# A fused two-layer transformer trunk on eight cores: value products in two pairs of PSUM banks in turn, side work in the free pair, unread products in grouped attention, packed rope parts, and joined stage seams

## Chip, cores and metric

The kernel runs on the 8 cores of one Trainium2 chip (two dies of four cores). Each core computes one element of the batch, with no exchange between cores. The metric is the device time in microseconds (us) of the slowest core, median over runs.

## What is computed

For each batch element there are 2048 tokens `x` and 256 context tokens, with D = 1024. Two layers follow each other (cut from the reference):

```
h = modulate(x, p['norm1_g'], sh1, sc1)        # rms_norm(x, g) * (1 + scale) + shift
hc = modulate(xc, p['norm1_g'], csh1, csc1)
o, oc = even_mixer(...) if layer_idx % 2 == 0 else odd_mixer(...)
x = x + g1 * o
x = x + g2 * swiglu(modulate(x, p['norm2_g'], sh2, sc2), w_gate, w_up, w_down)
```

`sh1 ... g2` are six slices of `silu(cond) @ ada_w + ada_b`. The even mixer joins latent attention (MLA: 8 heads of 64 + 32 rope features over all 2304 keys; queries and keys come out of a low rank and a norm) and neighbourhood attention (NA: 8 heads, a window of 8 by 16 on a grid 64 wide, with a bias). The odd mixer joins windowed grouped attention (GQA: 8 query heads on 2 key heads, a window of 128 and the context, a sink in the denominator) and differential attention (4 heads, two softmaxes each). A SwiGLU with 2816 hidden features follows each mixer.

## The kernel before

All work of a core is written out by hand, engine by engine, as one program of eight stages (`PHASES`): P0a projects for MLA, A0a is MLA, P0b projects for NA, A0b is NA with the output projection of layer 0, F0 is the first SwiGLU, P1 projects for layer 1, A1 is GQA and then differential attention with the output projection, F1 is the second SwiGLU. Tokens go in chunks (`CH`) of 512, four of them, and one of 256 for the context (chunk 4); `ORD` says in which order. Every engine runs its own in-order list; semaphores (`Sig`) tie them. Between stages that aren't in `FLOW` each engine waits until all five have ended the stage before (`begin`, `end`). SBUF is one tensor, `arena`, whose regions are given out by hand, PSUM is `ps`, eight banks of 512 f32 columns (`pb[0]` to `pb[7]`).

**Projection stages.** `proj_items` gives one list of items, and all engines walk it: at place i TensorE does the product of item i (`project`, L609) and the sum of squares of item i-2 (`sums`, into bank 5 or 6), ScalarE squares item i (L924) and computes Ln and Exp for the root of item i-2 (L947, L949), VectorE and GpSimd finish item i-3. In P0a a chunk has these items: `nrm` (the norm of x; ScalarE squares 8 blocks in one instruction, L896; VectorE scales them, L1166; GpSimd adds the shift, L1443), `cq`, `ckv`, `kr` (products of the modulated tokens), `qr`, `qn` (queries: rope part and rest), `kn` (keys), `v` (values; ScalarE copies them out, L909). The rope part of a head is 32 partitions high: for each `qn` and `kn` item GpSimd multiplies it by the root in two instructions of 32 partitions, straight into `q0` or `k0` (L1459); the rotation's sum is L1422. SP loads x of the next chunk in one piece when the modulated tokens of this one are there, and stores them.

**Attention stages.** `attn_steps` gives the list of steps and, in `side`, small pieces that run beside a step. A step is one block of 128 keys for a pair of heads and a chunk of queries. At step k TensorE does the scores of step k (L783, banks 0/1 or 2/3 in turn), the side pieces of step k (`beside`), and then the value products of step k-3 (`values`, L808). ScalarE takes the exponential (L962), VectorE masks in NA (L1285) and GQA (L1287). For MLA, NA and GQA the values of a head pair add up in banks 4 and 5 over all its steps; the denominator stands in the other half of each bank. When a pair is done, VectorE copies both out with four copies (`evacuate`, L1231 and L1232), and only then may the next pair's first value product write. VectorE (MLA: a reciprocal, L1254) or ScalarE (NA, GQA: Ln and Exp, L975 and L977, which wait for the four copies) inverts the denominator. Side pieces go to banks 6 and 7: in A0a and the GQA part of A1 quarters of a slab of `ada_w` (L698; POOL issues the loads, eight DMAs of a slab, L1476, three slabs in a ring), in A0b half output projections `opx` (L722) of the chunk before, whose results VectorE adds to x (L1293). Differential attention uses banks 4 to 7 for values and denominators.

**SwiGLU stages.** 22 hidden blocks (gate and up products, L863, banks 0 to 3), then 8 output blocks (L874, banks 4 to 7) of 22 products each. POOL issues the weight loads: gate and up in four groups each, `wd` in 22 pieces with one semaphore, of which TensorE waits for the last before the first output product. SP loads the modulated tokens of the first chunk (L1569) when the last value product of A0b is done.

Of the kernel before, what the change touches and what calls it, by code (L numbers as in the profile page):

```python
# [12 lines left out]
D = 1024  # L13
# [19 lines left out]
MT = {k: i * 128 for i, k in enumerate(['one', 'blk', 'p64', 'p32', 'rs0', 'rs1', 'triA', 'triB'])}  # L33
NMT = 128 * len(MT)

# [84 lines left out]
def proj_items(st):  # L120

    o, out = ORD[st], []
    if st == 'P0a':
        def front(c):
            return [('cq', c, 0), ('cq', c, 1), ('ckv', c, 0), ('kr', c, 0)]
        out = [('nrm', o[0], 0)] + [('gap', 0, i) for i in range(4)] + front(o[0]) + [('nrm', o[1], 0)]
        for k, c in enumerate(o):
            v = [[('v', c, t)] if t < ntile(c) else [] for t in range(4)]
            out += [('qr', c, 0), ('qn', c, 0), ('qn', c, 1)] + v[0] + [('qr', c, 1), ('qn', c, 2), ('qn', c, 3)]
            if k + 1 < len(o):  # L130
                out += front(o[k + 1])
            out += v[1] + [('kn', c, 0), ('kn', c, 1)] + v[2] + [('kn', c, 2), ('kn', c, 3)] + v[3]
            if k + 2 < len(o):
                out.append(('nrm', o[k + 2], 0))
        return out
    for c in o:
        v = [[('v', c, t)] if t < ntile(c) else [] for t in range(4)]
        if st == 'P0b':
            for j in range(4):
                out += [('hd', c, 'nq', j), ('hd', c, 'nk', j)] + v[j]  # L140
        else:
            w = [[('gv', c, t)] if t < ntile(c) else [] for t in range(4)]
            out += [('hd', c, 'gk', 0)]
            for j in range(4):
                out += ([('hd', c, 'gq', j)] if c < 4 else []) + v[j] + ([('hd', c, 'dq', j)] if c < 4 else []) + w[j] + [('hd', c, 'dk', j)]
    return out


def proj_rings(st):
# [3 lines left out]
    r = dict(seq=seq, q=ring(sel(lambda it: it[0] not in ('nrm', 'gap')), 5))  # L153
    ss = sel(lambda it: it[0] in ('nrm', 'ckv', 'qn', 'kn', 'hd') or it[0] == 'cq' and it[2] == 1)
    r['ss'] = ring(ss, 2, 5)
    r['R'] = ring(ss, 4)
    r['sq'] = ring(sel(lambda it: it[0] in ('cq', 'ckv', 'qr', 'qn', 'kn', 'hd')), 6)
    r['qb'] = ring(sel(ro), 2)
    r['B'] = ring(sel(ro), 2)
    r['A'] = ring(sel(lambda it: it[0] == 'qr'), 2) if st == 'P0a' else ring(sel(ro), 5)  # L160
    r['nrm'] = ring(sel(lambda it: it[0] == 'nrm'), 1)
# [6 lines left out]
def ss_of(it):  # L168
# [3 lines left out]
    if it[0] == 'qr':  # L172
        return ('qn', it[1], 2 * it[2] + 1)
# [33 lines left out]
def attn_steps(st):  # L207
# [8 lines left out]
    blocks = [('ada', l, s, j) for l, s in slabs for j in range(4)]  # L216
    every = {'mla': ((3, 8, 13), (3, 7, 11, 15)), 'gqa': ((3,), (3, 6))}
    todo, beside = {}, []
    for kind in kinds:
# [4 lines left out]
        for c, g in order:  # L224
            us = units(kind, c)
            if kind in ('na', 'dif') and g == 0:
                pos, put, small = 0, todo, beside
                todo, beside = {}, []
                if kind == 'dif':
                    o = 10  # L230
                    todo = {o: [('op', c, 0)], o + 3: [('op', c, 1)], o + 6: [('op', c, 2)], o + 9: [('op', c, 3)], o + 14: [('nss', c)]}
                else:
                    beside = [('opx', c, d, h) for d in range(8) for h in range(2)]
                if small:
                    sc, ns = small[0][1], 4 * len(us)
                    where = {}
                    for i, x in enumerate(small):
                        where.setdefault(3 if i == 0 else 8 + (i - 1) * (ns - 18) // 14, []).append(x)
                    for h in range(2):
                        where.setdefault(ns - 6 + h, []).append(('nsx', sc, h))  # L240
                else:
                    where = {}
            for i in range(len(us)):
                if kind in ('na', 'dif'):
# [1532 lines left out]
```

## Time and profile before

| | us |
|---|---|
| median of 3 runs (2953.7 to 3166.48) | 2955.34 |
| the profiled execution's own time | 2953.94 |
| its span on the slowest core (core 3) | 2952.4 |
| spans of the eight cores | 2933.4 to 2952.4 |
| busy: TensorE / ScalarE / VectorE / GpSimd | 2491.9 / 1415.1 / 969.5 / 636.1 |
| mean granted TensorE clock, share of full | 0.902 to 0.910 over the cores |

The span runs from the first to the last instruction of a core. A granted clock of 1.00 is 2.4 GHz, 0.50 is 1.2 GHz; a value between is a mean over a stretch. The stages of core 3 end at about 293 (P0a), 674 (A0a), 790 (P0b), 1093 (A0b), 1627 (F0), 1818 (P1), 2490 (A1, of which GQA to 1990) and 2952 us (F1).

### The profile page before, as it was taken

To read this page: it belongs to the slowest core of one execution; us is meant where nothing else is said; L and a number is where in the kernel's file an instruction comes from. 1 tells how busy PE (TensorE), PEld (TensorE's weight loads), DVE (VectorE), ACT (ScalarE), POOL (GpSimd) and SP (SyncE) were. 2 spreads that over 40 slices of the span, in tenths; PEclk is the share of its full clock that TensorE was granted. 3 is DMA by queue.
4 is the path that set the end of the run, shared out by engine and by line. 5 is a ranking of instruction groups with operands and counts; after the bars stand their busy time and mean duration, and the time that the engine had idled before them with its cause. 6 is when DMAs were issued, how large, how long until landed. Compare 5 with 4: busy or idle time off the path is not lost.

```text
span 2952.4 us, 39554 instructions; the slowest of 8 cores (2933.4 to 2952.4 us)
## 1 busy us (share of the span) xinstructions
PE 2491.9 (84%) x11986; PEld 1030.2 (35%) x11986; DVE 969.5 (33%) x1515; ACT 1415.1 (48%) x1966; POOL 636.1 (22%) x711
## 2 busy tenths in 40 slices
PE   2555789897877759999999996789898888999999
PEld 1111233333322224664444442222323233444444
DVE  1454232322365632221222564551222122211111
ACT  1464678786765511221221775668686774110100
POOL 4777221100111161110111444300011014100000
PEclk9666789899888879999999997659999999999999
DMA  8310563203322279211106202450010116811010
GB/s 144 100 51 16 71 100 44 43 15 127 72 70 79 79 157 172 72 54 55 43 29 153 69 23 44 60 106 1 29 43 36 44 65 118 160 65 61 15 54 29
DMA packets 146148, 204.23 MB, mean 69 GB/s; under 512 B 9632, under 2 KB 96032, under 8 KB 145952
## 3 DMA queue, kind: packets, MB, share of 16 engines
q0 software_dynamic: 58752, 73.82, 16.7%
q1 hardware_dynamic: 87200, 127.89, 13.1%
q8 instruction: 112, 1.84, 0.3%
q14 instruction: 84, 0.69, 0.1%
HBM read 221.46 MB, written 54.00 MB: 93 GB/s over the span
## 4 chain that ended last, share of the span: by engine, by line
PE 71%; DVE 8%; issue 7%; POOL 5%; ACT 5%; DMA 4%; DVEq 0%; another core or an unknown queue 0%; ACTq 0%; POOLq 0%; SPq 0%
PE ps L863 21%; PE ps L808 12%; PE ps L874 11%; PE ps L783 10%; PE ps L647 4%; PE ps L813 3%; PE ps L755 2%; DVE arena L1232 2%; POOL arena L1467 2%; PE ps L722 2%; PE ps L650 2%; DMA arena<-h_n 1%; DVE arena L1231 1%; DMA arena<-ada 1%; DMA arena<-xin 1%
## 5 line engine op out<-in xcount | busy, mean ns | idle before, releaser
L962 ACT ACTIVATE arena<-ps 128x1024 bf16<-128x1024 f32 (+5 forms) x856 | 763.4, 929 | 319.3 <-PE ps L783 313.4
L808 PE MATMUL ps<-arena 128*128 128x512 bf16 (+5 forms) x1712 | 542.3, 395 | 136.2 <-DVE arena L1232 108.3
L863 PE MATMUL ps<-arena 128*128 128x512 bf16 (+1 forms) x3168 | 649.3, 367 | 6.0 <-DVE arena L1389 2.8
L783 PE MATMUL ps<-arena 64*128 64x512 bf16 (+6 forms) x1712 | 416.6, 398 | 67.9 <-ACT arena L962 20.9
L863 PEld LDWEIGHTS ps<-arena 128*128 128x128 bf16 x3168 | 309.6, 98 | 343.6 <-issue 7.9
L1467 POOL TENSOR_SCALAR arena<-arena,mod 128x512 bf16<-128x512 f32 (+1 forms) x112 | 170.6, 1536 | 1117.4 <-DVE arena L1305 1117.4
L1090 ACT ACTIVATE arena<-ps 128x512 bf16<-128x512 f32 (+1 forms) x198 | 113.4, 573 | 618.4 <-PE ps L863 611.3
L874 PE MATMUL ps<-arena 128*128 128x512 bf16 (+1 forms) x1584 | 326.5, 369 | 5.4 <-DMA arena<-wd 5.4
L1389 DVE TENSOR_TENSOR arena<-ps,arena 128x512 bf16<-128x512 f32 (+1 forms) x198 | 130.8, 662 | 490.1 <-PE ps L863 461.9
L808 PEld LDWEIGHTS ps<-arena 128*128 128x128 bf16 x1712 | 136.8, 102 | 361.2 <-issue 297.5
L783 PEld LDWEIGHTS ps<-arena 64*128 64x128 bf16 (+1 forms) x1712 | 110.6, 98 | 392.7 <-issue 381.3
L1293 DVE SCALAR_TENSOR_TENSOR arena<-ps,mod,arena 128x512 f32<-128x512 f32 (+1 forms) x144 | 102.2, 719 | 415.9 <-PE ps L874 272.4
L874 PEld LDWEIGHTS ps<-arena 128*128 128x128 bf16 x1584 | 155.5, 98 | 175.2 <-issue 8.2
L647 PE MATMUL ps<-arena 128*128 128x512 bf16 (+1 forms) x776 | 172.7, 368 | 15.0 <-DMA arena<-h_n 13.3
L813 PE MATMUL ps<-arena,mats_s 128*128 128x512 bf16 x576 | 172.4, 381 | 0.0
L1476 POOL DMA_DIRECT2D arena<-ada x192 | 101.7, 606 | 311.4 <-PE ps L698 297.0
L1231 DVE COPY arena<-ps 64x512 f32<-64x512 f32 (+1 forms) x112 | 72.8, 650 | 268.8 <-PE ps L808 267.1
L924 ACT ACTIVATE arena<-ps 128x512 bf16<-128x512 f32 (+1 forms) x162 | 90.0, 556 | 125.1 <-PE ps L625 47.6
L1305 DVE SCALAR_TENSOR_TENSOR arena<-arena,modA 128x512 f32<-128x512 f32 (+1 forms) x112 | 98.1, 891 | 53.9 <-POOL arena L1467 28.4
L722 PE MATMUL ps<-arena 128*128 128x512 bf16 (+1 forms) x320 | 87.6, 410 | 29.2 <-DVE arena L1293 20.5
L1422 POOL TENSOR_TENSOR arena<-arena 128x512 f32<-128x512 f32 x64 | 87.3, 1365 | 109.0 <-DVE arena L1148 107.7
L647 PEld LDWEIGHTS ps<-arena 128*128 128x128 bf16 x776 | 74.5, 99 | 94.1 <-issue 23.0
(112 smaller groups left out, 2023.4 us busy)
## 6 DMA issues: line engine op xcount, KB each, us to landing
arena<-ada POOLq DMA_DIRECT2D x192, 128.0 KB, 5.5
arena<-xin SPq DMA_DIRECT2D x8, 2048.0 KB, 11.1
h_n<-arena SPq DMA_DIRECT2D x16, 1024.0 KB, 6.0
arena<-h_n SPq DMA_DIRECT2D x16, 1024.0 KB, 6.6
x_mid<-arena SPq DMA_DIRECT2D x32, 512.0 KB, 2.8
arena<-x_mid SPq DMA_DIRECT2D x8, 2048.0 KB, 10.5
arena<-wd POOLq DMA_DIRECT2D x44, 256.0 KB, 50.8
arena<-wg POOLq DMA_DIRECT2D x48, 192.0 KB, 18.8
```

What stands on the lines that cost most here:

```text
L647: ins = e.matmul(pb[b][:, 0:N], m['wi'][k][:, col:col + 128], m['h'][sl][:, k, 0:N], start=(k == 0), stop=(k == 7))
L722: ins = e.matmul(pb[b][:, 0:N], m['wo'][:, k, d * 128:(d + 1) * 128], rhs, start=(k == 0), stop=(k == 7))
L783: ins = e.matmul(pb[b + j][:, 0:hi - lo], lhs, rhs, start=True, stop=True)
L808: ins = e.matmul(pb[4 + j][:, lo:hi], lhs, P[:, j, 0:hi - lo], start=(i == 0), stop=last)
L813: ins = e.matmul(pb[6 + j][:, lo:hi], mt('one'), P[:, j, 0:hi - lo], start=(i == 0), stop=last)
L863: ins = e.matmul(pb[b][:, 0:N], m[w][gi][:, k, fo:fo + 128], h[:, k, 0:N], start=(k == 0), stop=(k == 7))
L874: ins = e.matmul(pb[b][:, 0:N], m['wd'][f][:, d * 128:(d + 1) * 128], m['act'][f][:, 0:N], start=(f == 0), stop=(f == NF - 1))
L962: e.activation(m['PT'][PTS[key]][:, :, 0:hi - lo], pair[SLOT[key]][:, :, 0:hi - lo], AF.Exp, scale=96 ** -0.5 if kind == 'mla' else 0.125) ...
L1090: e.activation(m['sg'][f % 2][:, 0:N], pb[b][:, 0:N], AF.Silu).then_inc(FREE_A[b].h, FREE_A[b].up((st, c, f)))
L1231: e.tensor_copy(m['val'][i][o, 0:N], pb[4 + j][o, 0:N])
L1389: e.tensor_tensor(m['act'][f][:, 0:N], pb[b][:, 0:N], m['sg'][f % 2][:, 0:N], ALU.mult).then_inc(FREE_D[b].h, FREE_D[b].up((st, c, f)))
L1467: e.tensor_scalar(h[:, b, 0:N], m['tmp'][b % 2][:, 0:N], Bc(b), None, ALU.add).then_inc(HB.h, HB.up((st, c, b)))
```

## The change

1. **Banks.** `pv_bank` gives the value sums of MLA, NA and GQA head pairs banks 4/5 and 6/7 in turn; side pieces go to the pair that the group of step k-3 doesn't use (`side_banks`), and their places within a group are given anew. In the tail of A0b the side pieces rotate over six banks.
2. **Ada slabs.** In A0a and GQA the first group (the first four in GQA) has no slab piece; later each group (every other one) takes all four quarters of a slab.
3. **Unread products.** In GQA 72 products of 512 columns, whose result nobody reads, stand beside steps 5 to nu+1 of each group (`fil`), four or five for each group.
4. **P0a.** New items `qp` and `kp` give the root in the layout of the rope part of four heads (three more products, Ln, Exp, into one more root tile); GpSimd multiplies all 128 partitions in one instruction (L1579 of the new kernel) and SP places the four bands with a DMA each (`place`). The norm is split into four squares, its sum and eight `nb` blocks that stand between other items, x comes in four pieces, values are copied out by VectorE. The first four ada slabs are loaded by 8 DMAs of 2048 columns and multiplied as they land.
5. **Seams.** The context chunk's tokens for P0b are loaded during A0a; the last chunk's value items close P0b and P1; x in A0b comes and goes in four pieces, each when its own piece is free; the bias tables come later in P0b. In the first chunk of F0 the output products run with f outside and d inside over all eight banks, and `wd` has four semaphores.

```
+def pv_bank(st, g):
+    return 4 if g[0] == 'dif' or GI[st][g] % 2 == 0 else 6
...
+        pair = 10 - pv_bank(st, (at if at[0] == 'att' else last)[1:4])
+            if x[0] == 'fil':
+                out[key] = pair + 1
+            elif at[0] != 'att':
+                out[key] = [pair, pair + 1, 0, 1, 2, 3][n % 6]
...
+            elif kind == 'mla' and c < 4 and 0 < n < 15:
+                where = {5 + 4 * j: [('ada',) + slabs[0] + (j,)] for j in range(4)}
+            elif kind == 'gqa':
+                where = {p: [('fil', n, p)] for p in range(5, nu + 2)}
+                if n >= 4 and n % 2 == 0:
+                    where.update({5 + j: [('ada',) + slabs[0] + (j,)] for j in range(4)})
...
         def beside(st, x):
+            if x[0] == 'fil':
+                b = SB[st][x]
+                fill((b,), None)
+                del held[b]
+                e.matmul(pb[b], mt('one'), mats[:, 0:512], start=True, stop=True)
+                return
...
-                    fill((4 + j,), (st,) + s[1:4])
-                ins = e.matmul(pb[4 + j][:, lo:hi], lhs, P[:, j, 0:hi - lo], start=(i == 0), stop=last)
+                    fill((B + j,), (st,) + s[1:4])
+                ins = e.matmul(pb[B + j][:, lo:hi], lhs, P[:, j, 0:hi - lo], start=(i == 0), stop=last)
...
-                for j in range(2):
-                    r = slice(64 * j + 32 * (it[2] % 2), 64 * j + 32 * (it[2] % 2) + 32)
-                    e.tensor_tensor((q0 if kind == 'qn' else k0)[64:96, 2 * it[2] + j, tok], rp[r, 0:N], R[r, 0:N], ALU.mult).then_inc(PF.h, PF.up(key))
+                e.tensor_tensor(m['pk'][i][:, 0:N], rp[:, 0:N], R[:, 0:N], ALU.mult).then_inc(PF.h, PF.up(q))
...
+                def place(it):
+                    e.wait_ge(PF.h, PF[(st,) + it])
+                    for n, h in enumerate((0, 2, 1, 3)):
+                        e.dma_start(out=(q0 if kind == 'qp' else k0)[64:96, 4 * j + h, t0:t0 + N], in_=m['pk'][i][32 * n:32 * n + 32, 0:N]
...
+                    if (st, ci) == ('F0', 0):
+                        for f in range(NF):
+                            gi = min(f // 6, 3)
+                            e.wait_ge(WGT[f'wd{gi}'].h, WGT[f'wd{gi}'][st])
+                            for d in range(8):
+                                b = dn_bank(st, c, d)
...
+                def load_pieces(c):
+                    for j in range(4):
+                        if p is not None:
+                            e.wait_ge(NX.h, NX[st, p, 2 * j + 1])
+                            e.wait_ge(XSP[j].h, XSP[j][st, p])
```

GpSimd's list in P0a, for one chunk of 512 tokens before (L1443 adds the shift, L1459 the rope parts, L1422 the rotation's sum):

```order
L1443 TENSOR_SCALAR arena<-arena,mod0 128x512 x8
L1459 TENSOR_TENSOR arena<-arena 32x512 x4
L1422 TENSOR_TENSOR arena<-arena 128x512
L1459 TENSOR_TENSOR arena<-arena 32x512 x4
L1422 TENSOR_TENSOR arena<-arena 128x512
L1459 TENSOR_TENSOR arena<-arena 32x512 x8
L1422 TENSOR_TENSOR arena<-arena 128x512
```

And for one chunk in the changed kernel (L1564 the shift, L1579 the packed rope parts, L1547 the rotation's sum):

```order
L1564 TENSOR_SCALAR arena<-arena,mod0 128x512 x3
L1579 TENSOR_TENSOR arena<-arena 128x512
L1564 TENSOR_SCALAR arena<-arena,mod0 128x512
L1547 TENSOR_TENSOR arena<-arena 128x512
L1564 TENSOR_SCALAR arena<-arena,mod0 128x512 x4
L1579 TENSOR_TENSOR arena<-arena 128x512 x2
L1547 TENSOR_TENSOR arena<-arena 128x512
L1579 TENSOR_TENSOR arena<-arena 128x512
L1547 TENSOR_TENSOR arena<-arena 128x512
```

Sixteen instructions of 32 partitions have become four of 128, and the eight shifts no longer stand in a row.

TensorE's list in GQA at the end of a head pair, before (L783 scores, L808 values, L698 a quarter of an ada slab; what an instruction waits for stands in brackets, `free_d4` and `free_d5` are VectorE's release of banks 4 and 5, `msk` a mask):

```order
L808 MATMUL ps<-arena 128x128 [waits msk]
L808 MATMUL ps<-arena 128x128
L783 MATMUL ps<-arena 128x384 [waits free_a2]
L783 MATMUL ps<-arena 128x384
L698 MATMUL ps<-cTb,arena 128x2 [waits aw2,ct]
L698 MATMUL ps<-cTb,arena 128x2 x7
L808 MATMUL ps<-arena 128x512 [waits free_a0,free_d4]
L808 MATMUL ps<-arena 128x512 [waits free_d5]
```

The same place in the changed kernel (L857 scores, L883 values, L775 an unread product):

```order
L883 MATMUL ps<-arena 128x128 [waits msk]
L883 MATMUL ps<-arena 128x128
L857 MATMUL ps<-arena 128x384 [waits free_a0]
L857 MATMUL ps<-arena 128x384
L883 MATMUL ps<-arena 128x512 [waits free_a2,free_a6]
L883 MATMUL ps<-arena 128x512
L857 MATMUL ps<-arena 128x384 [waits free_a2]
L857 MATMUL ps<-arena 128x384
L883 MATMUL ps<-arena 128x512 [waits free_a0]
L883 MATMUL ps<-arena 128x512
L857 MATMUL ps<-arena 128x256 [waits free_a0]
L857 MATMUL ps<-arena 128x256
L775 MATMUL ps<-mats_s 128x512 [waits free_d5]
```

The first value product of a pair no longer follows its predecessor's copies; the first unread product, three steps later, does.

## Rows read from the trace of the kernel before

**Rows 1.** Busy time by stage; columns PE, PEld, DVE, ACT, POOL, clock, DMA share, GB/s.

```profile
0.00:293.00 293.00, 134.54 (x534) 47.62 (x535) 118.08 (x174) 129.69 (x220) 196.95 (x181) 0.73 0.34 78
293.00:674.00 381.00, 321.12 (x1632) 128.38 (x1630) 126.12 (x138) 281.24 (x296) 67.77 (x128) 0.86 0.37 53
...
790.00:1093.00 303.00, 209.24 (x960) 72.17 (x960) 169.58 (x317) 153.10 (x219) 80.13 (x97) 0.80 0.36 95
...
1818.00:1990.00 172.00, 128.86 (x683) 36.49 (x684) 84.03 (x207) 106.58 (x155) 42.35 (x80) 0.62 0.55 89
```

**Rows 2.** Groups by form, one 512-token chunk of P0a, 183 to 231.3 us.

```profile
L1459 POOL TENSOR_TENSOR arena<-arena 32x512 bf16<-32x512 f32 x17 | 21.4, 1260 | 6.4 <-ACT arena L949 4.1 <-POOL arena L1422 0.2
...
L949 ACT ACTIVATE arena<-arena 128x512 f32<-128x512 f32 x11 | 6.9, 630 | 1.0
...
L1422 POOL TENSOR_TENSOR arena<-arena 128x512 f32<-128x512 f32 x3 | 4.2, 1395 | 4.3 <-DVE arena L1148 4.2
```

**Rows 3.** P0a, one middle chunk and the last, columns as in rows 1.

```profile
183.00:231.30 48.30, 27.94 (x83) 8.71 (x84) 25.80 (x33) 27.56 (x44) 37.54 (x28) 0.68 0.24 77
231.30:293.00 61.70, 34.51 (x94) 9.81 (x95) 27.18 (x37) 34.13 (x60) 45.31 (x36) 0.64 0.05 18
```

**Rows 4.** Timeline of P0a, the second chunk's first products and the end: start us, us, instruction, count.

```profile
89.83 3.57 PE L625 MATMUL ps<-arena 128*128 128x512 bf16 x8 [5.84 <-POOL arena L1443]
...
271.92 16.68 POOL L1459 TENSOR_TENSOR arena<-arena 32x512 bf16<-32x512 f32 x12 [0.88 <-ACT arena L949]
...
292.75 1.86 PE L783 MATMUL ps<-arena 96*128 96x512 bf16 x4 [12.08 <-SPq L1693]
```

**Rows 5.** Waits in A0a, 300 to 672 us: us in total, times, longest.

```profile
PE ps L808 <- DVE arena L1232: 42.6, 38, 2.5
...
PE ps L698 <- DMA arena<-ada: 8.9, 1, 8.9
```

**Rows 6.** Timeline of two ends of a head pair in A0a.

```profile
497.48 0.68 DVE L1231 COPY arena<-ps 64x512 f32<-64x512 f32 x1 [4.86 <-PE ps L808]
...
504.76 15.21 ACT L962 ACTIVATE arena<-ps 128x1024 bf16<-128x1024 f32 x16 [0.57 <-PE ps L783]
...
518.48 0.68 DVE L1231 COPY arena<-ps 64x512 f32<-64x512 f32 x1 [13.93 <-PE ps L808]
```

**Rows 7.** Timeline from A0a into P0b.

```profile
680.05 3.57 PE L647 MATMUL ps<-arena 128*128 128x256 bf16 x16 [13.33 <-DMA arena<-h_n]
```

**Rows 8.** Waits in A0b, 790 to 1093 us.

```profile
ACT arena L975 <- DVE arena L1232: 58.1, 20, 14.2
...
PE ps L808 <- DVE arena L1232: 38.9, 35, 4.9
```

**Rows 9.** Timeline from A0b into F0.

```profile
1054.94 4.10 SPq L1569 DMA_DIRECT2D arena<-h_n  x1
...
1078.12 1.41 DVE L1293 SCALAR_TENSOR_TENSOR arena<-ps,mod,arena 128x512 f32<-128x512 f32 x2 [21.23 <-DMA arena<-xin]
...
1079.12 13.26 PE L722 MATMUL ps<-arena 128*128 128x512 bf16 x48 [17.50 <-DVE arena L1293]
...
1093.05 3.18 PE L863 MATMUL ps<-arena 128*128 128x512 bf16 x14 [0.67 <-DMA arena<-h_n]
...
1176.32 5.98 PE L874 MATMUL ps<-arena 128*128 128x512 bf16 x18 [5.41 <-DMA arena<-wd]
```

**Rows 10.** Grouped attention, 1850 to 1990 us, groups by form, ACT alone.

```profile
L975 ACT ACTIVATE arena<-arena,es_sink 128x512 f32<-128x512 f32 x15 | 10.8, 722 | 24.8 <-DVE arena L1232 24.8
```

**Rows 11.** Timeline of the start of A1 and of one head group.

```profile
1830.10 0.35 PE L698 MATMUL ps<-cTb,arena 128*128 128x2 bf16 x8 [7.98 <-DMA arena<-ada]
...
1889.25 0.72 ACT L975 ACTIVATE arena<-arena,es_sink 128x512 f32<-128x512 f32 x1 [1.74 <-DVE arena L1232]
...
1898.89 0.72 ACT L975 ACTIVATE arena<-arena,es_sink 128x512 f32<-128x512 f32 x1 [1.57 <-DVE arena L1232]
```

**Rows 12.** A stretch of F1, columns as in rows 1.

```profile
2700.00:2800.00 100.00, 100.00 (x465) 45.32 (x464) 18.97 (x27) 13.13 (x22) 0.00 (x0) 1.00 0.13 45
```

More of the change, by code:

```diff
@@ L145, in proj_items @@
                 out += ([('hd', c, 'gq', j)] if c < 4 else []) + v[j] + ([('hd', c, 'dq', j)] if c < 4 else []) + w[j] + [('hd', c, 'dk', j)]
+        out += sum(last, [])
     return out
+NORM = ('nsq', 'nrm', 'nb', 'gap', 'qp', 'kp')
 def proj_rings(st):
@@ L243, in attn_steps @@
-            for i in range(len(us)):
-                if kind in ('na', 'dif'):
+            nu = len(units(kind, c))
+            k0 = len(steps)
+            if kind == 'dif' and g == 0:
+                pos, put, todo = 0, todo, {}
+                todo = {10: [('op', c, 0)], 13: [('op', c, 1)], 16: [('op', c, 2)], 19: [('op', c, 3)], 24: [('nss', c)]}
+            if kind == 'na' and g == 0:
+                small, beside = beside, [('opx', c, d, h) for d in range(8) for h in range(2)]
+            where = {}
@@ L245, in attn_steps @@
+            for p, w in where.items():
+                assert 5 <= p < nu + 2
+                side.setdefault(k0 + p, []).extend(w)
+            for i in range(nu):
+                if kind == 'dif':
                     steps += put.pop(pos, [])
-                    for x in where.pop(pos, []):
-                        side.setdefault(len(steps), []).append(x)
                     pos += 1
-                elif c < 4 and blocks and i in every[kind][n % 2]:
-                    side.setdefault(len(steps), []).append(blocks.pop(0))
@@ L450, in program @@
     HST = [sig(f'hst{i}', 16) for i in range(2)]
+    XSP = [sig(f'xsp{i}', 16) for i in range(4)]
     XST = sig('xst', 16)
@@ L462, in program @@
     PF = sig('pf')
+    XP = [sig(f'xp{i}', 16) for i in range(4)]
+    PK = [sig(f'pk{i}', 16) for i in range(4)]
     H = sig('h')
@@ L1569, in load_h, with load_h0 @@
             e.dma_start(out=h[sl][:, :, 0:CH[c][1]], in_=chunk(src, c)).then_inc(HL[sl].h, HL[sl].up((st, c)))
+        def load_h0(c):
+            st = 'P0b'
+            sl = slot_of(st, c)
+            hs = HST[slot_of('P0a', c)]
+            e.wait_ge(hs.h, hs['P0a', c])
+            dst = PM[st]['hc'] if c == 4 else PM[st]['h'][sl][:, :, 0:CH[c][1]]
+            e.dma_start(out=dst, in_=chunk(HD['n10'], c)).then_inc(HL[sl].h, HL[sl].up((st, c)))
         def store_h(st, c, h, dst):
@@ new lines, in sp @@
+                for j in range(4):
+                    load_part(0, j)
+                load_cs(st, o[0])
+                load_cs(st, o[1])
+                for j in range(4):
+                    load_part(1, j)
+                keep(0)
+                for k, c in enumerate(o):
+                    more = k + 2 < len(o)
+                    if more:
+                        load_part(k + 2, 0)
+                    place(('qp', c, 0))
+                    if more:
+                        load_part(k + 2, 1)
+                        load_part(k + 2, 2)
+                    place(('qp', c, 1))
+                    if more:
+                        load_part(k + 2, 3)
+                    if k + 1 < len(o):
+                        keep(k + 1)
+                    place(('kp', c, 0))
+                    if more:
+                        load_cs(st, o[k + 2])
+                    place(('kp', c, 1))
```

399 lines of the change are left out of this document (255 added, 144 removed).

## The prediction

> **What bounds the kernel now.** I read busy time by stage first [rows 1], since the sum hides four kinds of stage. F0, P1 and F1 leave TensorE almost no idle time and the change hardly touches them. The stages to look at are P0a (293 us, TensorE busy 134.5), A0a (381 us, busy 321 at a granted clock of 0.86), A0b (303 us, 0.80) and GQA (172 us, 0.62). Then I read, inside each, what ends the waits. In P0a the groups by form [rows 2] and the chunk stretches [rows 3] show GpSimd busiest: 37.5 of 48.3 us, 21.4 of them in rope instructions of 32 partitions that cost 1.26 us each, as much as a whole 128-partition one (1.40). At the end twelve of them run alone for 16.7 us [rows 4]. In A0a the timeline shows a head pair every 21.00 us (497.48 to 518.48), of which sixteen exponentials take 15.21 us, 0.951 each; the rest of the period is the stall behind VectorE's copies [rows 6]. The table of waits puts 42.6 us of TensorE's idle time there, and TensorE runs at half clock for a while after each stall, which the waits don't count [rows 5]. A0b has 38.9 us of the same wait, and ScalarE's own wait for the same copies, 58.1 us [rows 8]; in GQA the latter is 24.8 us over 15 pairs [rows 10]. The seams come from the timeline: 680.05 [rows 7], 1054.94 to 1093.05 and 1176.32 [rows 9], 1830.10 [rows 11].
>
> **P0a.** Sixteen rope instructions of 1.26 us go (17 in the row, one of the next chunk) and four of 1.40 come, so GpSimd's 37.5 us a chunk becomes 37.5 - 21.4 + 5.6 = 21.7. ScalarE loses four value copies (of about the Exp's length, 0.6 each) and gains four roots, 0.63 for the Exp and as much for the Ln: 27.6 - 2.4 + 5.0 = 30.2 us; VectorE takes the copies, 25.8 + 2.8 = 28.6. ScalarE is then the busiest engine. GpSimd now reaches 78% of its period; ScalarE at 78% would mean 38.7. Bounds: 30.2 (ScalarE never idle) and 48.3 (latency sets the pace already). I take 40, near the row of today's busiest engine, because the chain product, square, sum, Ln, Exp, finish stays. From 89.83 [rows 4] to 231.3 [rows 3] are three periods, 141.5 us: 120, -21.5. The first chunk's norm starts earlier and in pieces: -5. The last stretch is 61.7 us [rows 3]; without the lone 16.7 us, with a placing DMA at the end, I take 48: -13.5. Part: **-40**, bounds -75 and +5 (no shorter period, and 80 placing DMAs that hold SP up at the end). SP's queue matters here: a placing waits for GpSimd, and behind it stand loads of x and the store of tokens; x has a whole period to come.
>
> **A0a.** Value sums in the other pair of banks let TensorE go on at a pair's end. Now 16 pairs of 18 steps and 4 context pairs of 2 steps, 296 steps, at 0.951 us [rows 6] make 281.5; I add 12 for the start and for the way from the last exponential through copies, reciprocal and product to the barrier: 293.5 against 381, **-87**. This holds the 8.9 us in which the first slab was waited for [rows 5], as the first pair has no slab piece now. Next bound is TensorE itself: four 512-column products at 0.22 us (3.18 / 14 [rows 9]) are 0.9 us a step, beside 0.95. Bounds: -98 (0.91 us a step) and -50 (some 40% of today's stall left, since side pieces now wait for the previous pair's copies). Slab 6 comes behind the weights of P0b and A0b, and four faster pairs leave less time for both; up to 10 us, inside the bounds.
>
> **P0b.** Its first product waits until 680.05 for tokens that it asked for when the stage began at 674 [rows 7]; loaded ahead, -5.5. Four value items at the end cover the last root chain: -3, bounds 0 and -5. **-8.5**.
>
> **A0b.** The 38.9 us of TensorE's wait [rows 8] go, but ScalarE's wait for the copies doesn't: it still needs the denominator, in order, before its next exponential. So a good part of the stall reappears on ScalarE. I take **-20**, half; bounds 0 and -45 (all of it and the clock with it). The norm's pieces still hold VectorE's masks up.
>
> **Seam to F0.** The last chunk's x lands at 1078.12 and TensorE waits 17.5 us for VectorE's residual; the tokens of F0 land just before 1093.05, 38 us after their issue, in one queue with that x [rows 9]. In the new order x is asked for as soon as the previous chunk's norm lets a piece go, and six banks take output products without a residual. F0 then starts when its tokens are there, with 2 MB less ahead of them: I take 1075, **-18**, bounds 0 and -23. Of the 5.41 us before the first output product of F0 [rows 9] I count 4, since f outside lets the first 6 pieces of `wd` be used when they land; a start 18 us earlier with the same weight traffic could give it all back, which is that bound of 0. **-4**.
>
> **P1 and A1.** P1's end: -2. The first slab's wait at A1's start, 7.98 us [rows 11], goes: **-8**. A GQA pair takes 9.64 us (1889.25 to 1898.89 [rows 11]). ScalarE is busy 106.6 / 16 = 6.7 us of it [rows 1] and waits 24.8 / 15 = 1.65 for the copies [rows 10], which stays; with 0.4 of gaps that is 8.7, -0.94 for 16 pairs, **-15**. Cover for the 72 unread products is ScalarE: at full clock they add 72 x 0.22 = 16 us to 128.9 x 0.62 = 80 us of real work, well under 16 x 8.7 = 139. If the clock stayed at 1.2 GHz, 160 + 31 = 191 us would stand against today's 172, +19: that is the other bound.
>
> **Sum.** -40 - 87 - 8.5 - 20 - 18 - 4 - 2 - 8 - 15 = -202.5. The profiled execution took 2953.94 us, so 2751.4; the median of the runs is 1.4 above it, so **2752**.
>
> **Rivals.**
> *The clock keeps falling where gaps stay* (A0b and GQA). ScalarE still waits for the copies once a pair, 1.65 us and more, and TensorE then runs dry; today's 0.62 and 0.80 may be due to that as much as to the banks. Against it stands that TensorE's own wait goes. Then A0b gives 0 instead of -20 and GQA costs 19 instead of giving 15: 2752 + 20 + 34 = 2806. The Trainium skill (TensorE: Matmul & The Clock Gate, A second HAM failure mode: psum-queue depth-cycling) says that frequent short idles between groups of products, with PSUM banks cycling, are enough to make the clock swing between its two levels; today's 0.62 in GQA agrees with it. By that rule this rival would be the outcome.
> *P0a keeps its period.* The new roots and SP's sixteen placings a chunk take the place of GpSimd's work. For it: the chunk is a chain of six engine hand-overs per item. Against: GpSimd is 78% busy and ends the stage alone. 2752 + 40 = 2792. The Trainium skill (Perfetto Trace Analysis, DMA Optimizations) warns that DMAs of under 2 KB carry a significant cost per transfer; a placing moves rows of 1 KB. No row here has such a transfer.
> *Slower: denser attention holds the clock at 1.2 GHz.* Place: A0a, A0b, GQA. Products at that level start 0.43 us apart (3.57 us for eight [rows 4]), so a step of A0a costs 1.7 us and a pair 30.9 instead of 17: +222. A0b's 209 us of busy time at 0.80 is 167 at full clock, 334 at half, against 283 forecast: +51. GQA +34 more. Time 3059. It decides once two thirds of the steps run so. Against it: where TensorE never idles, as in 2700 to 2800 us, the granted clock is 1.00 on eight busy cores [rows 12].
> That the unread products and the bank change don't do what they say is the first rival's case.
>
> **How the numbers follow.** Forecast 0.68 (own range 2712 to 2795), clock rival 0.14, P0a rival 0.10, slower 0.03, and 0.05 for more than I count (near 2695, both P0a at 33 us a chunk and A0b whole). The range 2690 to 2825 takes in 2806 and 2792 with some play and leaves out the slow case. Within 2% of 2955, about what a measurement of this kernel can tell from no change, means over 2896: only several misses together reach that, 0.02. Slower by over 2%: 0.03. Faster: 0.95.
>
> **What would show it.** Right: in P0a a chunk every 40 us, ScalarE the busiest; a pair of A0a every 17 us with no wait of L883 for the copies and a clock near 1; GQA pairs 8.7 us apart with a clock over 0.8; F0 starting some 175 us earlier than 1093 with no wait for `wd` over 3 us. Wrong: waits of A0a's slab products for copies or DMAs beyond 10 us; ScalarE's wait for copies grown in A0b; unread products 0.43 us apart; the first F0 products again held by the load of tokens or by weights.

## The result, and the profile after

The changed kernel took 2843.61 us (median of 4 runs) against 2954.52 for the kernel before on the same chip: a ratio of 0.9623, 95% interval 0.9602 to 0.9645. (One execution in four of each kernel fell in a slower state of the chip, 7 to 10% longer, and the ratio leaves it out.) It is faster, by 111 us, where 202.5 had been forecast (2752, range 2690 to 2825).

The loss against the forecast has places. The table gives, for each stage, the time from its first TensorE product to that of the next stage, as the median of the eight cores. Lines and numbers of one core are from the slowest core of the run, unless another is named.

| | P0a | A0a | P0b | A0b | F0 | P1 | GQA | differential | F1 |
|---|---|---|---|---|---|---|---|---|---|
| before | 291.2 | 381.9 | 110.1 | 300.6 | 535.5 | 192.7 | 171.2 | 501.1 | 461.1 |
| after | 281.4 | 324.1 | 107.4 | 274.5 | 530.3 | 188.4 | 167.4 | 499.7 | 462.0 |
| gained | 9.8 | 57.8 | 2.7 | 26.1 | 5.2 | 4.3 | 3.8 | 1.4 | -0.9 |
| forecast | 40 | 92.5 | 3 | 38 | 4 | 2 | 23 | 0 | 0 |

(The joins are counted where they fall: 5.5 us of P0b's term in A0a, the seam to F0 in A0b, the first slab in GQA.) P0a, A0a, A0b and GQA fall short by 30, 35, 12 and 19 us, together 96; 91.6 us are missing in all, as some other stages gave a little more than forecast.

The same stages of the profile after, in its stage windows, with the columns of [rows 1] (P0a, A0a, A0b, GQA):

```profile
0.00:281.60 281.60, 144.64 (x584) 51.91 (x594) 126.04 (x189) 142.04 (x257) 115.03 (x98) 0.79 0.39 90
281.60:605.70 324.10, 290.01 (x1601) 117.36 (x1632) 126.73 (x138) 278.23 (x296) 68.21 (x129) 0.95 0.47 64
...
712.70:990.70 278.00, 191.41 (x942) 71.82 (x960) 167.08 (x316) 151.54 (x220) 89.29 (x108) 0.85 0.41 103
...
1709.40:1879.40 170.00, 124.14 (x718) 39.59 (x732) 82.28 (x207) 105.71 (x155) 42.32 (x80) 0.77 0.57 90
```

GpSimd's busy time in P0a fell from 197 to 115 us, and the stage by 11 only on these cores. A0a's clock rose from 0.86 to 0.95. In GQA the clock rose from 0.62 to 0.77, and TensorE's busy time hardly fell although its real work ran faster: the unread products are in it.

**P0a.** TensorE's timeline, the first product of the last three chunks; it answers to [rows 3, 4]:

```profile
135.59 3.57 PE L684 MATMUL ps<-arena 128*128 128x512 bf16 x8 [6.24 <-POOL arena L1564]
...
184.47 3.57 PE L684 MATMUL ps<-arena 128*128 128x512 bf16 x8 [6.24 <-POOL arena L1564]
...
233.17 3.57 PE L684 MATMUL ps<-arena 128*128 128x512 bf16 x8 [5.91 <-POOL arena L1564]
```

The periods are 48.9 and 48.7 us (49.1 and 48.3 before), and each chunk still waits for the last shift. Only the last stretch is short: 281.63 - 233.17 = 48.5 us, 48 forecast.

**A0a.** Timeline at one of the first four pair ends, where a context pair of two steps follows a long one (VectorE L1346 copies, L1370 reciprocal; PE L766 is a slab product); it answers to [rows 6]:

```profile
353.94 0.68 DVE L1346 COPY arena<-ps 64x512 f32<-64x512 f32 x1 [2.88 <-PE ps L883]
...
356.85 3.35 DVE L1370 RECIPROCAL arena<-arena 128x512 f32<-128x512 f32 x1
...
360.92 0.41 DVE L1346 COPY arena<-ps 64x256 f32<-64x256 f32 x1
...
362.02 0.34 PE L766 MATMUL ps<-cTb,arena 128*128 128x2 bf16 x8 [3.45 <-DVE arena L1347]
...
363.54 1.02 ACT L1065 ACTIVATE arena<-ps 128x1024 bf16<-128x1024 f32 x1 [3.80 <-PE ps L857]
```

VectorE makes the short pair's copies only behind the long pair's reciprocal of 3.35 us, 7 us after the first copy. The slab product at step 5 goes to just that pair of banks: it waits 3.45 us with scores and values queued behind it, and ScalarE then waits 3.80. So the first four periods are 24.3 to 27.0 us. Later ones, from the copies:

```profile
422.52 0.68 DVE L1346 COPY arena<-ps 64x512 f32<-64x512 f32 x1 [3.01 <-PE ps L883]
...
440.72 0.68 DVE L1346 COPY arena<-ps 64x512 f32<-64x512 f32 x1 [2.66 <-PE ps L883]
...
457.93 0.68 DVE L1346 COPY arena<-ps 64x512 f32<-64x512 f32 x1 [3.01 <-PE ps L883]
```

18.20 and 17.21 in turn: 17.1 was forecast for all.

**Seam to F0.** Timeline (PE L796 output projections, L943 gate and up; SP L1695 the load of F0's tokens), for [rows 9]:

```profile
944.88 1.03 PE L796 MATMUL ps<-arena 128*128 128x512 bf16 x4
...
955.62 15.38 PE L796 MATMUL ps<-arena 128*128 128x512 bf16 x59 [9.71 <-DVE arena L1382]
...
960.58 0.48 SPq L1695 DMA_DIRECT2D arena<-h_n  x1
...
990.74 9.49 PE L943 MATMUL ps<-arena 128*128 128x512 bf16 x34 [19.74 <-DMA arena<-h_n]
```

The tokens are asked for at 960.58 and TensorE waits 19.74 us for them. From the last projections beside attention (944.88; 1046.77 in the kernel before) to F0 it is 45.9 us; before it was 46.3. The seam gained nothing. F0's first output products, in contrast, waited for VectorE's last hidden block only (1.05 us), not for `wd`.

**GQA.** Timeline of one pair (ACT L1065 exponentials, L1079 denominator; PE L857 scores) and two rows of the waits from 1750 to 1870 us, for [rows 10, 11]:

```profile
1841.10 0.40 PE L857 MATMUL ps<-arena 64*128 64x256 bf16 x2 [1.64 <-ACT arena L1065]
...
1849.05 0.72 ACT L1079 ACTIVATE arena<-arena,es_sink 128x512 f32<-128x512 f32 x1 [1.71 <-DVE arena L1347]
...
1851.34 0.40 PE L857 MATMUL ps<-arena 64*128 64x256 bf16 x2 [1.64 <-ACT arena L1065]
...
ACT arena L1079 <- DVE arena L1347: 23.0, 12, 2.1
ACT arena L1065 <- PE ps L857: 22.9, 39, 1.3
```

This pair takes 10.2 us. The mean of the stage is 10.4; before it was 10.0, and the 9.64 of [rows 11] was one of the short ones. ScalarE waits some 1.9 us for the copies, then TensorE 1.64 us for ScalarE, which in turn waits 22.9 us in twelve pairs for scores. The kernel before had this last wait too, here in fifteen pairs (waits, 1850 to 1990 us):

```profile
ACT arena L962 <- PE ps L783: 22.7, 52, 1.1
```

A1's first slab no longer holds the stage up (7.98 us before, [rows 11]); the longer pairs took half of that back.

### The profile page after: what moved, and what is told of

Its sections match the earlier page's. It is cut to its first block, busy times and chain, and to the rows that moved or that the text cites. A ratio compares the mean times of both kernels' runs of the same rounds, so it can differ in the third digit from the quotient of the medians.

```text
span 2840.3 us, 39828 instructions; the slowest of 8 cores (2831.0 to 2840.3 us)
## 1 busy us (share of the span) xinstructions
PE 2432.9 (86%) x11869; PEld 1024.6 (36%) x12094; DVE 971.9 (34%) x1530; ACT 1421.8 (50%) x2003; POOL 561.1 (20%) x628
## 4 chain that ended last, share of the span: by engine, by line
PE 70%; issue 8%; DVE 7%; ACT 7%; POOL 4%; DMA 3%; POOLq 0%; ACTq 0%; DVEq 0%; another core or an unknown queue 0%; SPq 0%
PE ps L943 22%; PE ps L883 11%; PE ps L969 10%; PE ps L857 9%; PE ps L888 3%; PE ps L707 3%; PE ps L829 2%; ACT arena L1065 2%; DVE arena L1347 2%; POOL arena L1564 2%; PE ps L796 2%; PE ps L710 1%; PE ps L684 1%; PE ps L957 1%; DVE arena L1346 1%
## 5 line engine op out<-in xcount | busy, mean ns | idle before, releaser
L1065 ACT ACTIVATE arena<-ps 128x1024 bf16<-128x1024 f32 (+5 forms) x856 | 757.7, 929 | 235.7 <-PE ps L857 230.2
L943 PE MATMUL ps<-arena 128*128 128x512 bf16 (+1 forms) x3112 | 648.1, 368 | 29.7 <-DMA arena<-h_n 19.7
L883 PE MATMUL ps<-arena 128*128 128x512 bf16 (+5 forms) x1644 | 488.3, 376 | 36.1 <-DVE arena L1343 12.6
L857 PE MATMUL ps<-arena 64*128 64x512 bf16 (+6 forms) x1712 | 392.9, 379 | 97.2 <-ACT arena L1065 64.2
L943 PEld LDWEIGHTS ps<-arena 128*128 128x128 bf16 x3168 | 309.9, 98 | 365.9 <-issue 31.3
L969 PE MATMUL ps<-arena 128*128 128x512 bf16 (+1 forms) x1383 | 285.1, 365 | 2.6 <-DMA arena<-wd 1.2
L857 PEld LDWEIGHTS ps<-arena 64*128 64x128 bf16 (+1 forms) x1712 | 106.4, 95 | 414.6 <-issue 403.9
L883 PEld LDWEIGHTS ps<-arena 128*128 128x128 bf16 x1712 | 135.0, 100 | 209.0 <-issue 132.5
L969 PEld LDWEIGHTS ps<-arena 128*128 128x128 bf16 x1408 | 137.8, 98 | 148.8 <-issue 1.7
L707 PE MATMUL ps<-arena 128*128 128x512 bf16 (+1 forms) x767 | 171.3, 367 | 13.2 <-DVEq L544 7.9
L1596 POOL DMA_DIRECT2D arena<-ada x160 | 84.8, 589 | 264.7 <-PE ps L766 250.2
L1346 DVE COPY arena<-ps 64x512 f32<-64x512 f32 (+1 forms) x112 | 72.8, 650 | 130.9 <-PE ps L883 128.6
L1050 ACT ACTIVATE arena<-ps 128x512 f32<-128x512 f32 (+1 forms) x172 | 95.7, 556 | 40.2 <-PE ps L728 31.1
L1547 POOL TENSOR_TENSOR arena<-arena 128x512 f32<-128x512 f32 x64 | 89.9, 1405 | 127.9 <-DVE arena L1252 126.9
L1052 ACT ACTIVATE arena<-arena 128x512 f32<-128x512 f32 (+1 forms) x172 | 102.4, 595 | 16.3 <-ACT arena L1050 0.7
## 6 DMA issues: line engine op xcount, KB each, us to landing
arena<-ada POOLq DMA_DIRECT2D x160, 128.0 KB, 6.3
```

The costliest lines, as they stand in the source:

```text
L707: ins = e.matmul(pb[b][:, 0:N], m['wi'][k][:, col:col + 128], h[:, k, 0:N], start=(k == 0), stop=(k == 7))
L857: ins = e.matmul(pb[b + j][:, 0:hi - lo], lhs, rhs, start=True, stop=True)
L883: ins = e.matmul(pb[B + j][:, lo:hi], lhs, P[:, j, 0:hi - lo], start=(i == 0), stop=last)
L943: ins = e.matmul(pb[b][:, 0:N], m[w][gi][:, k, fo:fo + 128], h[:, k, 0:N], start=(k == 0), stop=(k == 7))
L969: ins = e.matmul(pb[b][:, 0:N], m['wd'][f][:, d * 128:(d + 1) * 128], m['act'][f][:, 0:N], start=(f == 0), stop=(f == NF - 1))
L1052: e.activation(R, R, AF.Exp, scale=-0.5).then_inc(RS.h, RS.up(q))
```

## Experiments

Four theories came out of this. T1: the banks made A0a's and A0b's gain. T2: P0a's period is a closed chain (first products, squares, sum, root, shifts, first products), not the busiest engine. T3: F0's tokens are late because SP asks for them behind other work. T4: in GQA ScalarE's wait for the copies sets the pair. Each was set against a rival. Stage times below are medians over the cores, as in the table.

**The banks undone.**

```
-    return 4 if g[0] == 'dif' or GI[st][g] % 2 == 0 else 6
+    return 4
```

> The changed kernel, but every head pair's value sums stand in banks 4 and 5 again and all side pieces in 6 and 7; nothing else is undone. Theory (the banks made A0a's gain): TensorE waits for VectorE's copies at each pair's end again, about 2.5 us and half clock behind it, so a pair of the last three chunks goes from 17.5 back to about 21 us and A0a from 324 to about 370; A0b from 278 to about 290, GQA from 170 to about 172; whole kernel about 2905. Rival (slabs that no longer stand at the start of a pair and are there in time made it): A0a stays under 340 and the kernel under 2865.

A0a 364.4, A0b 302.2, GQA 169.9 us; the profiled execution spans 2919.0. The waits of A0a have the old row back, in the form of [rows 5]:

```profile
PE ps L883 <- DVE arena L1347: 45.9, 38, 2.9
```

T1 holds. The banks are worth 40.3 us in A0a and 27.7 in A0b, more than the 20 forecast there. In A0b they are worth all of the stage's gain (26.1), so everything else in it, the seam included, is worth nothing. In GQA the medians differ by 2.5 us only, and the cores of this run lie between 161.8 and 171.1.

**No unread products.**

```
-                where = {p: [('fil', n, p)] for p in range(5, nu + 2)}
+                where = {}
```

> The changed kernel without the 72 unread products of GQA. Theory: a head pair's 10.1 us is a chain in which ScalarE waits for the copies (about 1.9 us) and TensorE then waits for ScalarE (1.64 us each), so the unread products don't shorten it: GQA stays at 170, within 4 us, while its clock falls from 0.77 to about 0.65. Rival A (they hold the clock and are worth it): GQA 180 or more. Rival B (they cost TensorE time in front of the value products): GQA 163 or less.

GQA took 160.6 us, 6.8 less, at a clock of 0.65 on the slowest core: rival B. (The cores took 155.3 to 162.2 us, against 164.2 to 170.0 with the products.) The unread products lift the clock and cost more than that brings, while the pair is a chain of waits. The kernel as a whole took 2843.7, because the slowest core took 470.1 us in F1, where the changed kernel's took 462.8.

**Slab pieces later, F0's tokens first.**

```
-                where = {5 + 4 * j: [('ada',) + slabs[0] + (j,)] for j in range(4)}
+                where = {8 + 3 * j: [('ada',) + slabs[0] + (j,)] for j in range(4)}
...
                     elif st == 'A0b':
+                        if k + 2 == len(o):
+                            load_first()
                         load_pieces(o[k + 1])
```

(`load_first` holds the two waits and the load that stood behind the last chunk's x.)

> Two edits in different stages of the changed kernel. In A0a the four slab pieces stand at steps 8, 11, 14, 17 of a group instead of 5, 9, 13, 17. Theory: the first piece waits up to 4.3 us for the copies of the context pair, which VectorE makes behind the reciprocal of the long pair; the periods of the first four pairs go from 25.6 on average to about 21.5 and those of 18.2 to 17.3: A0a 324 to about 303. Rival (the short context pairs themselves cost it, by value products that wait for copies): A0a over 317. At the end of A0b SP asks for F0's first tokens before the last chunk's x and the store of the chunk before. Theory: they land before the last output projections end and F0 starts about 19 us earlier within its part (A0b 278 to about 259), with up to 5 us more in F0 for weights. Rival (weights fill the queues anyway): the wait for the tokens stays over 10 us; or F0 gives all 19 us back at its second group of weights. Kernel about 2805.

A0a 301.6, A0b 257.6, F0 535.7, the kernel 2815.45 us. Timeline of the seam:

```profile
924.95 1.03 PE L796 MATMUL ps<-arena 128*128 128x512 bf16 x4
...
925.25 0.36 SPq L1695 DMA_DIRECT2D arena<-h_n  x1
...
935.69 15.35 PE L796 MATMUL ps<-arena 128*128 128x512 bf16 x60 [9.71 <-DVE arena L1382]
...
950.87 4.48 PE L943 MATMUL ps<-arena 128*128 128x512 bf16 x20
```

The load goes out 0.3 us after the last projections beside attention have begun, and F0 starts without a wait, 16.9 us sooner; F0 gives 5.4 back. Both theories hold to about 2 us. The Trainium skill (DMA: Bandwidth & Descriptors, Rules for kernel authors) says to issue a DMA early and wait for it late; the trace agrees: the same load took 7.1 us when it was asked for at 925.25, and 29.8 us in the changed kernel at 960.58, with the weights already under way. F1 lost 5.7 us, on the slowest core one wait of 6.8 us for `wd` (1.2 in the changed kernel).

**Squares between the first products; denominators later.**

```
-                out += front(o[k + 1])
-            out += mixed([('kn', c, 2), ('kn', c, 3), ('kp', c, 1)] + v[3], sq(o[k + 2]) + [('nrm', o[k + 2], 0)] if k + 2 < len(o) else [])
+                out += mixed(front(o[k + 1]), sq(o[k + 2]) + [('nrm', o[k + 2], 0)] if k + 2 < len(o) else [])
+            out += [('kn', c, 2), ('kn', c, 3), ('kp', c, 1)] + v[3]
...
-                    for g in late.get(k - 4, []):
+                    for n, kind in ((4, 'mla'), (5, 'na'), (6, 'gqa')):
+                        for g in late.get(k - n, []):
...
```

(VectorE's product with the inverted denominator moves by as many steps, in a cut of the same form.)

> Two edits in different stages of the changed kernel. In P0a the four squares and the sum of the norm of the chunk after next stand between the first products (cq, ckv, kr) of the next chunk, where ScalarE waits 8 to 12 us, instead of after them. Theory (the period of 48.7 us is a closed chain: first products, squares, sum, root, eight blocks, first products): period 48.7 to about 40, P0a 281.6 to about 255. Rival (the period is the number of hand-overs per item, whatever their order): over 46 us, P0a over 274. In GQA ScalarE takes the denominators two steps later, in A0b one step later (VectorE's product likewise). Theory: ScalarE no longer waits for the copies, a GQA pair goes from 10.1 to about 8.5 us (170 to 145) and A0b from 278 to about 268. Rival (half clock and masks set the pair): GQA over 163. Kernel about 2785.

GQA took 125.0 us (167.4), A0b 250.3 (274.5), P0a 276.1 (281.4), the kernel 2778.01. Stage window of GQA, columns as in [rows 1]:

```profile
1679.80:1804.20 124.40, 105.15 (x730) 37.35 (x731) 82.20 (x207) 104.62 (x154) 42.32 (x80) 0.91 0.81 117
```

A pair costs 7.8 us, of which ScalarE works 6.5, and the clock stands at 0.91. T4 holds here, with 42.4 us where 25 were expected; in A0b the later denominators brought 24.2 where 10 were. In P0a the second and third period fell to 45.0 (136.58 to 181.62), short of the 40 of T2 and under the 46 of its rival: the loop is a part of the period, not all of it.

**The kernel before, with GpSimd relieved.**

```
-[64:96, 2 * it[2] + j, tok], rp[r, 0:N], R[r, 0:N], ALU.mult)
+[64:96, 2 * it[2] + j, t0:t0 + 64], rp[r, 0:64], R[r, 0:64], ALU.mult)
...
```

> The kernel before, with its 32-partition rope products of P0a cut from 512 to 64 columns (the rest of the rope rows is filled with zeros once, at the start), so that part of q0 and k0 is left out. GpSimd's busy time in a middle chunk falls from 37.5 to about 20 us, the change's whole relief and more, without new roots or placings. Theory (the period is a closed chain of first products, norm and shift, in which GpSimd's rope work doesn't stand): the period stays at 48, within 1.5 us, only the last stretch shortens by 12 us or more, P0a 292.8 to about 281. Rival (the forecast's: the busiest engine sets the period): 42 us a chunk or less, P0a 265 or less.

Stage window of P0a and the first products of three chunks (PE L625):

```profile
0.00:291.30 291.30, 133.07 (x533) 47.17 (x533) 149.09 (x179) 129.67 (x220) 129.93 (x181) 0.75 0.33 78
...
138.24 3.57 PE L625 MATMUL ps<-arena 128*128 128x512 bf16 x8 [3.74 <-POOL arena L1445]
...
186.95 3.57 PE L625 MATMUL ps<-arena 128*128 128x512 bf16 x8 [3.74 <-POOL arena L1445]
...
235.18 3.57 PE L625 MATMUL ps<-arena 128*128 128x512 bf16 x8 [3.71 <-POOL arena L1445]
```

GpSimd works 130 us instead of 197, and the periods stay at 48.7 and 48.2. This is the clearest of the runs: the engine with the most work, 78% of its period, did not set the period. The last stretch fell by 5.3 us (61.5 to 56.2), not by 12, as GpSimd's rope products there then wait for ScalarE's roots (21.8 us in all, 4.4 before). The zero fills at the start delay the first full chunk by 4.9 us, so P0a ends at 291.0.

**The joined kernel.**

```
+                out += mixed(a, nb(o[k + 1])[4:] if k + 1 < len(o) else [])
...
+            out += mixed([('kn', c, 2), ('kn', c, 3), ('kp', c, 1)] + v[3], nb(o[k + 2])[:4] if k + 2 < len(o) else [])
...
-                    if (st, ci) == ('F0', 0):
+                    if ci == 0:
...
```

(`nb` are the shift blocks. The edits of the third and fourth run are in it too; another line puts two shift blocks at each item for the first full chunk.)

> The edits of the two runs before joined (slab pieces at 8, 11, 14, 17; F0's tokens asked for first; denominators later; norm squares between the first products), with two more. In P0a the first four shift blocks stand among the last key and value items of the chunk before (for the first full chunk two blocks stand at each item). Theory (the chain again): the period goes from 45.0 to about 38, P0a to about 250. Rival (hand-overs per item): over 43, P0a over 268. In F1 the first chunk's output products also run with f outside and d inside over eight banks. Theory: the wait of 6.8 us for the last piece of wd goes, F1 463. Rival: the wait moves to the first piece, F1 stays at 470. Other stages as in the two runs: A0a 302, A0b 234, F0 536, GQA 124. Kernel about 2710.

2745.37 us; P0a 263.5, A0a 301.1, A0b 235.6, F0 529.2, GQA 126.6, F1 462.6 (so F1's `wd` wait is gone). First products of P0a's full chunks:

```profile
85.25 3.57 PE L688 MATMUL ps<-arena 128*128 128x512 bf16 x8 [6.77 <-POOL arena L1570]
...
126.80 3.57 PE L688 MATMUL ps<-arena 128*128 128x512 bf16 x8 [2.89 <-POOL arena L1570]
...
171.26 3.57 PE L688 MATMUL ps<-arena 128*128 128x512 bf16 x8 [1.63 <-POOL arena L1570]
...
215.13 3.57 PE L688 MATMUL ps<-arena 128*128 128x512 bf16 x8 [2.89 <-POOL arena L1570]
```

The periods are 41.6, 44.5 and 43.9 us. TensorE's wait for the last shift is down to 1.6 to 2.9 us, so there is little left to gain from it. What sets the rest is not shown: the rival names the hand-overs per item, with a bound of 43, but P0a as a whole is under the 268 that it gave. Against the fourth run the first period lost 4.1 us, the others 0.6 and 1.1, and the first full chunk begins 5.7 us sooner (90.94 there). Two cores ended 20 us and more later than the rest, each with 126 us in P0b:

```profile
564.90:690.90 126.00, 123.96 (x504) 54.85 (x504) 27.90 (x40) 83.51 (x146) 3.42 (x1) 0.81 0.25 82
```

**The joined kernel without the unread products.** The edit is that of the second run.

> The joined kernel without the 72 unread products. Theory (they cost TensorE more than the clock gives back, as with the earlier denominators): GQA 118, within 4 us, at a clock near 0.75. Rival (with ScalarE no longer waiting, TensorE never runs dry, and the products keep its clock at 0.91): GQA 130 or more without them.

GQA 123.5 us by the median core against 126.6: neither the theory's 118 nor the rival's 130. The cores part: five held a clock of 0.86 to 0.89 and took 122.1 to 124.8 us, three stood at 0.77 to 0.79 and took 128.7 to 130.8.

**Later denominators in the kernel before.** The edit is the second half of the fourth run's, in the kernel with one pair of banks and without unread products.

> The kernel before (one pair of banks, no unread products), with the denominators of GQA taken two steps later and those of A0b one step later. Theory (ScalarE's wait for the copies is what sets the pair in GQA; the banks decide in A0a and A0b): GQA 171 to 150 or less, A0b 302 to 280 to 295. Rival (TensorE's own wait for the copies takes its place while the banks don't alternate): GQA over 160.

GQA grew from 171.2 to 180.2 us and A0b from 300.6 to 306.6: the rival, and worse than it said. Timeline of one pair end (VectorE L1232 and L1233 the copies, PE L808 values, ACT L962 exponentials):

```profile
1901.20 0.68 DVE L1232 COPY arena<-ps 64x512 f32<-64x512 f32 x1 [2.01 <-PE ps L808]
...
1904.16 0.58 PE L808 MATMUL ps<-arena 128*128 128x512 bf16 x1 [0.84 <-DVE arena L1233]
...
1905.28 0.81 ACT L962 ACTIVATE arena<-ps 128x768 bf16<-128x768 f32 x1 [2.90 <-PE ps L783]
...
1912.55 0.68 DVE L1232 COPY arena<-ps 64x512 f32<-64x512 f32 x1 [2.00 <-PE ps L808]
```

TensorE's first value products wait for the copies with the next scores behind them, so ScalarE waits 2.90 us for scores at the place where it used to compute the denominator. It now does that later, on top. So T4 holds only where TensorE's own wait is gone.

**The joined kernel timed, with and without the unread products.**

> The joined kernel again, timed in rounds against the kernel before. In its first run six cores ended at 2716 to 2724 us and two at 2735 and 2744, these two with P0b at 126 instead of 107 us and a clock of 0.81 there. Theory (a chance event of two cores, no property of the kernel): the median is 2718 to 2726, the ratio to before 0.921, and P0b is back at 107 on those cores. Rival (the kernel brings it about): the median stays at 2740 or more.

> The joined kernel without the unread products, timed on the same chip. Theory (they are worth nothing once both waits are gone: GQA 123.5 without against 126.6 with, by the median core): the two medians agree within 4 us. Rival: more than 6 us apart, either way.

2723.73 us with them (ratio to before 0.9224, interval 0.9206 to 0.9242) and 2724.92 without (0.9225, 0.9204 to 0.9246). P0b took 107 to 108 us on all cores. GQA took 124.5 with and 128.0 without them here, the other way round than in the runs before. Without them the cores part again. Stage windows of GQA on core 3 and on core 7:

```profile
1635.10:1757.30 122.20, 96.23 (x683) 33.76 (x684) 82.22 (x207) 103.38 (x154) 42.31 (x80) 0.89 0.78 126
...
1621.40:1753.20 131.80, 111.42 (x682) 34.20 (x683) 82.70 (x207) 104.31 (x154) 42.32 (x80) 0.73 0.72 117
```

With them all eight cores took 123.8 to 128.0 us, at 0.87 to 0.93 (125.0 to 131.6 in the first run of the joined kernel). In these two runs the products cost some 2 us on a core that holds its clock without them (core 3, 124.5 with them) and spared some 7 on one that does not (core 7, 124.4); in the time of the kernel the runs can't be told apart. The joined kernel beats the changed one: 0.9224 against 0.9623 of the kernel before.

## Why the prediction was right or wrong

Two steps failed in their mechanism, the pace of P0a and the seam to F0, and one wait was left out in GQA. In A0a the mechanism was right and the size was not.

**P0a, 40 forecast, 9.8 measured.** The last stretch was right (61.5 to 48.5 us, -13.0 of -13.5). The step that failed is "GpSimd now reaches 78% of its period; ScalarE at 78% would mean 38.7": it took the busiest engine for the pace. The busy times themselves came out (184.5 to 233.2 us: GpSimd 22.2, ScalarE 30.4, VectorE 27.3 us; 21.7, 30.2 and 28.6 forecast), but the busiest engine then works 62% of the period, not 78. The period stayed at 48.7 in the changed kernel and in the one with GpSimd relieved. Moving the norm's squares took 3.8 and 3.7 us off the second and third period, moving the shifts as well another 0.6 and 1.1, and 4.1 off the first: parts of the loop that leads from one chunk's first products to the next's. The rival "P0a keeps its period" was the outcome, though not for the reason that it puts first: the placings landed after 1.8 us (median of 60), and the period was there before the new roots. What it has for it, the hand-overs per item, comes nearer: with the loop loosened 42 to 44 us remain, but that these are the hand-overs was argued, not tried. The first chunk's -5 was nil (first products at 90.02 against 89.83).

**A0a, 92.5 with its join, 57.8 measured.** The mechanism was right: with the banks undone 40.3 us return. Two sizes were off. The four context pairs were taken as two steps of 0.951 us each, a long and a short pair together 19.0 us where 24.3 to 27.0 were measured; they cost a slab product's wait for copies made behind a reciprocal, which the bound named ("side pieces now wait for the previous pair's copies") but the value left out. Every second pair lost a further 0.9 us in the same way. Moving the pieces three steps returned 22.5 us. Of the rest, 5.4 us are the base, as the prediction read a core whose stage took 387.3 us (292.75 to 680.05 [rows 4, 7]) and the table has the median core; and the first four periods still take 20.1 to 22.8 us with the pieces moved, 8 more than counted. The join with P0b was right: TensorE's wait there fell from 13.33 [rows 7] to 7.89 us.

**A0b and the seam, 38 forecast, 26.1 measured.** The banks gave 27.7 for a term of 20. That a part of the stall would come back on ScalarE was right: taking its denominators later brought another 24.2. The seam's -18 failed in "F0 then starts when its tokens are there, with 2 MB less ahead of them": I had not followed SP's own list, in which the load stands behind the last pieces of x and the store of the chunk before, and so behind VectorE's and GpSimd's norm. It was asked for 15.7 us after the last projections beside attention, into the weights. Asking first brought 16.9.

**GQA, 23 with its slab, 3.8 measured.** The slab's wait went. The sum "6.7 + 1.65 + 0.4" left out ScalarE's wait for scores, as long again as that for the copies: by 22.9 us in twelve pairs it makes 6.7 + 1.9 + 1.9 = 10.5, and 167.4 / 16 = 10.5 was measured. The term stood in the trace before, 22.7 us in fifteen pairs, and the sum gives no reason why it should go. The gain of 0.94 a pair was counted from a single pair of 9.64 us, too, where the mean was 10.0. The unread products were wrongly held to be covered by ScalarE; in this chain they stood in front of scores, 6.8 us in all.

**P0b, F0, P1** were right to 2.3 us each.

**The clock rival** foresaw that ScalarE's wait for the copies, 39.1 us in A0b (58.1 before), keeps the clock down (0.85 and 0.77; with later denominators 0.88 and 0.91), but its prices, 0 in A0b and +19 in GQA, did not come: 26.1 and 3.8 us were gained. The Trainium skill's rule named with it (TensorE: Matmul & The Clock Gate, A second HAM failure mode: psum-queue depth-cycling) puts a swinging clock down to short idles between groups of products; the trace agrees as far as the clock of GQA goes, from 0.55 (later denominators in the kernel before) to 0.91 (the same in the changed kernel) with the waits left in it and the same real work. That the stages would not gain did not follow from it. The slower rival is ruled out: where A0a's side pieces don't stall, its clock is 1.00:

```profile
403.00:500.00 97.00, 93.76 (x551) 38.25 (x560) 41.24 (x43) 92.93 (x99) 24.91 (x48) 1.00 0.68 93
```

## What to carry to other kernels

Two engines that wait for the same event at the same place hide each other's wait: in GQA taking away TensorE's alone (the banks) was worth 2.5 us, no more than the cores differ, ScalarE's alone cost 9.0, and ScalarE's on top of TensorE's brought 42.4; so test such removals together. It isn't the unread products that join the two: without them in any of the kernels GQA took 171.2 us with neither removal, 160.6 with the banks (8.0 of the gain is the slab's wait), 180.2 with the later denominators, and 123.5 and 128.0 with both. An engine that is 78% busy need not be the pace of a stage: follow one chunk's loop from product to product, and relieve the engine once to see whether the period moves. And for every load that is to come earlier, read what stands ahead of it in its issuing engine's own list.

## What the runs showed of the hardware

In one run two cores had a granted clock of 0.81 through P0b, which took 126 us instead of 107, though TensorE worked 124 of them (0.98 and 107 to 108 us on the other six, two of the same die among them); the same kernel again had none of it. Unread products raised GQA's clock by 0.10 to 0.13 on the slowest cores; in the joined kernel some cores held 0.89 without them, in 122.1 us, while others of the same run stood at 0.73 to 0.80 and took 127.6 to 131.8. F1 took 461 to 472 us depending on the core in the third run, where nothing in it was edited, with one wait for `wd` of 6.8 us on the slowest. With its first chunk's output products f outside it took 462.5 to 462.7 on all cores in both runs of the joined kernel; in the first run without the unread products two cores still took 473.5 and 470.9, in the second none over 463.5; why is left open.
